# A hybrid decoder layer on eight cores: TensorE and VectorE work of the layer's middle put in another order

### Which function is being tuned?

```python
h = rms_norm(x, g_pre_mix)
rq, rk, rv, rg, aq, ak, av = split(h @ w_in)
# retention, in chunks of 128: inner = (q k^T * decay) v ; cross = (q * q_decay) @ state
ret = group_norm(inner + cross) * silu(rg)
# dilated attention: windows (128,1), (512,4), (2048,16), joined by their softmax sums
out = sum_i softmax(lse)_i * attention_i(aq, ak, av)
mix = concat([ret, out]) @ w_out
x = x + rms_norm(mix, g_post_mix)
h = rms_norm(x, g_pre_ffn)
f = (silu(h @ w_gate) * (h @ w_up)) @ w_down
x = x + rms_norm(f, g_post_ffn)
```

### Which lines change?

On TensorE, far scores are a function; groups 0 and 1 run before the two halves of the last `gather`, groups 2 and 3 after it. Far values and retention scores stand directly behind each other in two places, with the P_RV and P_GATE products cut at other points, and the first retention sums come two k-blocks of P_GATE earlier. On VectorE, the last pair of decayed retention scores comes ahead of the softmax weights; the split of P_OUT's two halves moves from before and between the first chunk's normalisation to behind it; far additions move up. No operation is added or removed.

```diff
--- before.py
+++ after.py
@@ -680,12 +680,11 @@
                     last = own(P_RQK, hT_own, "own_proj", a, a, half * KT // 2, (half + 1) * KT // 2)
                 if half == 0:
                     last.then_inc(S["rqk_half"], 1)
-            gather(CHUNKS - 1, 0)
-            gather(CHUNKS - 1, 1)
-
-            pe.wait_ge(S["kfar_loaded"], 32)
-            pe.wait_ge(S["near_sum"], PAIRS)
-            for g in range(DIL // 4):
+
+            def far_scores(g):
+                if g == 0:
+                    pe.wait_ge(S["kfar_loaded"], 32)
+                    pe.wait_ge(S["near_sum"], PAIRS)
                 if g >= 2:
                     pe.wait_ge(S["own_copied"], 1 + g)
                 for cl in range(4):
@@ -694,6 +693,13 @@
                         last = nc.tensor.matmul(ps[32 * p:32 * p + 32, FAR_BANK[g], cl * FAR:(cl + 1) * FAR], qz[:, p, :, r:OWN:DIL],
                                                 kT_far[:, :, r % QUADS, p * QUAD + r // QUADS * (P // DIL):p * QUAD + (r // QUADS + 1) * (P // DIL)], start=True, stop=True)
                 last.then_inc(S["f_done"], 1)
+
+            far_scores(0)
+            far_scores(1)
+            gather(CHUNKS - 1, 0)
+            gather(CHUNKS - 1, 1)
+            far_scores(2)
+            far_scores(3)
 
             def turn_qk(a):
                 pe.wait_ge(S["rqk_done"], a + 1)
@@ -770,21 +776,20 @@
             far_values(1)
             ret_scores((2, 3))
             pe.wait_ge(S["own_copied"], 5)
-            own(P_RV, hT_own, "own_proj", 1, RV_BANK, 0, 3)
+            own(P_RV, hT_own, "own_proj", 1, RV_BANK, 0, 6)
             far_values(2)
-            own(P_RV, hT_own, "own_proj", 1, RV_BANK, 3, 6)
             ret_scores((4, 5))
-            far_values(3)
             own(P_RV, hT_own, "own_proj", 1, RV_BANK, 6, KT)
             pe.wait_ge(S["f_out"], 1)
-            own(P_GATE, hT_own, "own_proj", 0, 2, 0, 4)
+            own(P_GATE, hT_own, "own_proj", 0, 2, 0, 1)
+            far_values(3)
             ret_scores((6, 7))
-            own(P_GATE, hT_own, "own_proj", 0, 2, 4, 6)
+            own(P_GATE, hT_own, "own_proj", 0, 2, 1, 4)
             pe.wait_ge(S["state_ready"], 1)
             pe.wait_ge(S["rs_used"], RET_HEADS)
             ret_sums(0, 0)
             ret_sums(0, 1)
-            own(P_GATE, hT_own, "own_proj", 0, 2, 6, KT)
+            own(P_GATE, hT_own, "own_proj", 0, 2, 4, KT)
             pe.wait_ge(S["own_copied"], 6)
             ret_sums(1, 0)
             ret_sums(1, 1)
@@ -1509,6 +1514,8 @@
             far_sums(2)
             decayed_scores((4, 5))
             far_sums(3)
+            wide = lambda t, a: t[:, a * 8:a * 8 + 8].unsqueeze(2).broadcast_to([P, HEADS, HD])
+            decayed_scores((6, 7))
             dve.wait_ge(S["m_exp"], 1)
             V.tensor_tensor(total, e_near, den, ALU.mult)
             then(V.tensor_tensor(ah(top), ah(e_far), far_den, ALU.mult))
@@ -1516,9 +1523,6 @@
             then(V.reciprocal(total, total))
             V.tensor_tensor(e_near, e_near, total, ALU.mult)
             then(V.tensor_tensor(e_far, e_far, total, ALU.mult))
-            wide = lambda t, a: t[:, a * 8:a * 8 + 8].unsqueeze(2).broadcast_to([P, HEADS, HD])
-            decayed_scores((6, 7))
-            split(2 * P_OUT)
 
             def centre(a):
                 dve.wait_ge(S["ro_done"], a + 1)
@@ -1563,17 +1567,18 @@
             centre(0)
             weigh_near(0)
             variance(0)
-            split(2 * P_OUT + 1)
-            normalise(0)
-            gate(0)
             dve.wait_ge(S["f_loaded"], 16 * QUADS)
             add_far(0)
             weigh_near(1)
+            normalise(0)
+            gate(0)
             centre(1)
+            split(2 * P_OUT)
             mix_low(0, [0])
+            split(2 * P_OUT + 1)
             variance(1)
+            mix_low(0, [1])
             add_far(1)
-            mix_low(0, [1])
             split(2 * P_OUT + 2)
             normalise(1)
             gate(1)
```

### What did one profiled run look like?

One profiled execution on the slowest core, in us unless ns is written; L12 is line 12 of the kernel. 1 busy time (PEld: TensorE's weight loads), 2 busy tenths in 40 slices (PEclk: granted clock), 3 DMA queues, 4 the chain that ended last, 5 costly groups with the idle time before them and its releaser, 6 DMA issues.

```text
span 565.7 us, 9468 instructions; the slowest of 8 cores (562.1 to 565.7 us)
## 1 busy us (share of the span) xinstructions
PE 552.0 (98%) x3788; PEld 465.9 (82%) x3788; DVE 329.1 (58%) x633; ACT 260.3 (46%) x415; POOL 18.5 (3%) x30
## 2 busy tenths in 40 slices
PE   7999999999999999999998999999999999999996
PEld 5778888888888888888887877787888888888884
DVE  4797432446543564444489638778856765555444
ACT  4778333333433243332465442575745555444241
POOL 0010000000000000000000002110000000000000
PEclk9999999999999999999999999999999999999999
DMA  7973543643544345432898815695797556676301
GB/s 206 331 255 77 157 134 85 222 135 119 150 132 134 97 144 141 131 119 65 257 349 268 251 52 174 137 321 229 229 304 268 200 200 220 236 260 242 112 20 74
DMA packets 47355, 102.30 MB, mean 181 GB/s; under 512 B 9936, under 2 KB 28624, under 8 KB 41424
## 3 DMA queue, kind: packets, MB, share of 16 engines
q1 hardware_dynamic: 37712, 96.27, 53.3%
q10 hardware_dynamic: 9600, 5.43, 3.4%
HBM read 86.46 MB, written 14.17 MB: 178 GB/s over the span
## 4 chain that ended last, share of the span: by engine, by line
PE 89%; DVE 4%; DMA 2%; issue 1%; SPq 1%; POOL 1%; ACT 0%; DVEq 0%; POOLq 0%
PE ps L525 77%; PE ps L560 7%; DMA raw_k<-in_k_tiles 2%; DVE ring L1326 2%; PE ps L605 1%; PE ps L579 1%; SPq L376 1%; PE ps L532 1%; PE ps L752 1%; POOL stat L1694 1%; PE ps L717 0%; PE ps L694 0%; SPq L372 0%; DVE near_out L1356 0%; PE ps L743 0%
## 5 line engine op out<-in xcount | busy, mean ns | idle before, releaser
L525 PE MATMUL ps<-ring,hT 128*128 128x512 f32 x672 | 157.5, 391 | 0.0
L525 PEld LDWEIGHTS ps<-ring,hT 128*128 128x128 f32 x672 | 124.5, 188 | 26.2 <-issue 0.7
L525 PE MATMUL ps<-ring,h2T 128*128 128x512 f32 x528 | 121.7, 389 | 0.3 <-DVE h2T L1587 0.3
L525 PEld LDWEIGHTS ps<-ring,h2T 128*128 128x128 f32 x528 | 99.0, 188 | 20.9 <-DVE h2T L1587 0.5
L525 PE MATMUL ps<-ring,hT_own 128*128 128x512 f32 x288 | 70.5, 397 | 5.5 <-DVE ring L1326 3.3
L881 ACT ACTIVATE ring<-raw,firsts 128x512 fp32r<-128x512 f32 x104 | 66.8, 713 | 5.0 <-DMA raw<-in_q_tiles 3.0
L525 PEld LDWEIGHTS ps<-ring,hT_own 128*128 128x128 f32 x288 | 53.0, 188 | 18.1 <-issue 6.7
L1260 DVE SCALAR_TENSOR_TENSOR ring<-raw,firsts,ring 128x512 fp32r<-128x512 f32 x96 | 65.2, 742 | 0.5 <-ACT ring L881 0.5
L525 PE MATMUL ps<-down_w,aT 128*128 128x512 f32 x264 | 61.7, 390 | 0.0
L525 PEld LDWEIGHTS ps<-down_w,aT 128*128 128x128 f32 x264 | 49.5, 188 | 10.3
L1181 ACT ACTIVATE silu<-ps,rstd 128x256 f32<-128x256 f32 x22 | 10.4, 474 | 70.8 <-PE ps L525 67.9
(11 more groups left out here) (184 smaller groups left out, 548.5 us busy)
## 6 DMA issues: line engine op xcount, KB each, us to landing
raw<-in_ffn_halves SPq DMA_DIRECT2D x20, 1024.0 KB, 6.9
down_raw<-in_down SPq DMA_DIRECT2D x11, 1024.0 KB, 9.7
xin<-in_x SPq DMA_DIRECT2D x16, 512.0 KB, 4.3
xT<-in_xT SPq DMA_DIRECT2D x14, 512.0 KB, 4.0
k_cols<-k_out SPq DMA_DIRECT2D x64, 64.0 KB, 1.8
raw<-in_out_halves SPq DMA_DIRECT2D x4, 1024.0 KB, 6.2
p_blocks<-p_block SPq DMA_DIRECT2D x8, 384.0 KB, 2.3
probT<-p_blocks SPq DMA_DIRECT2D x32, 96.0 KB, 2.8
```

What stands on the lines that cost most here:

```text
L525: last = nc.tensor.matmul(dst, stationary(s, k), moving(m, k), start=start and k == ks[0] and n == 0, stop=stop and k == ks[-1] and n == 2)
```

### How fast was the old version?

| | |
|---|---|
| time, median of 3 runs | 567.3 us (567.03 to 568.16) |
| the profiled execution's own time | 567.49 us |
| its span (slowest core, core 6) | 565.7 us |
| spans of cores 0 to 7 | 565.5, 562.2, 563.4, 562.8, 562.1, 565.3, 565.7, 563.8 us |
| mean granted TensorE clock, cores 0 to 7 | 0.995, 0.999, 0.999, 0.998, 1.000, 0.996, 0.999, 0.998 |
| busy: PE, PEld, DVE, ACT, POOL | 552.0, 465.9, 329.1, 260.3, 18.5 us |
| chain of waits, by engine | PE 89%, DVE 4%, DMA 2%, issue 1%, SPq 1%, POOL 1% |

### What happened to the run time?

New time over old: 1.0045, so close to no change.

The changed kernel takes 570.4 us (median of 9 runs) beside 567.5 us for the kernel before in the same rounds; the ratio is 1.0045, 95% interval 1.003 to 1.006. The change made the kernel slower, by about 2.5 us by the ratio (2.9 us between the medians). The few executions of either kernel in which one die ran at a lower clock throughout are left out of the ratio.

What follows compares the result with a forecast made beforehand. TensorE, busy 552.0 of 565.7 us, was taken as the bound, leaving few gaps to win. -1.9 + 0.4 = -1.5 us on core 6, some -3 on cores 0 and 5, about -2 overall: 565.3 us, range 563.5 to 567.5.

Steps and rivals of the forecast that it cites:

- The first step: Behind the far scores: long history products among them give instruction fetch time, shrinking the 2.17 us gap to about 0.3, -1.9 us on core 6.
- The second half of the claim: Behind the far scores' gap on core 0: the clock fell to 0.59 and 0.72, worth another 1.7 us.
- The second step: Output projection: later splits ready the first chunk about 1.4 us sooner, but delay P_OUT + 1's load; net +0.4 us.
- The strongest way to the other side: P_OUT + 1's loads land over 6 us after late start, TensorE waits 3 us, issue gap moves elsewhere: 568.8 us; slower 0.12.

### Why was the prediction wrong?

**What happened.** The change made the kernel slower, 570.4 us for 567.5 (ratio 1.0045, 1.003 to 1.006), because it put VectorE's splits of the output weights' first panel behind the first chunk's normalisation. A raw weight place is free only once its half is split, so the loads of the second panel were issued 8.0 us later than before (at 347 to 351 us of the span instead of 339 to 342), and TensorE waited 2.27 us in the mean for the first of them, with its clock lower behind the wait on most cores. With these two splits alone back in their old places the kernel took 565.7 us, 0.4% under before (ratio 0.996, 0.994 to 0.998). With the splits left late but the second panel loaded into places of its own, its second half only after the far attention rows that VectorE adds had landed, it took 565.8 us (ratio 0.998, 0.995 to 1.001), with no wait for that panel on any core. VectorE's new order alone, put on the kernel before, took 572.1 us.

**The forecast** was 565.3 us, with a range of 563.5 to 567.5: a gain of 1.9 us at the far scores, and 0.4 us given back at the output projection.

**The first step, the gap behind the far scores, was right in kind and too large in size.** Behind the 128 small matmuls of the far scores TensorE idled for nothing that the profile names; the forecast read this as instructions that come too slowly, and took 1.9 us from the slowest core's gap of 2.17 us. On that core the gap became 0.91 us. Over the eight cores the gap went from 1.60 to 0.53 us in the mean, so 1.07 us. The second half of the claim, that the lower clock behind the gap goes, held: on cores 0 and 5 the 12 matmuls there went from 4.4 to 2.9 us, 0.38 us as a mean over eight cores. These are 1.5 us a core where 1.7 had been forecast: that figure came from two stretches of which the first began inside the gap, where a low clock costs nothing. Alone, the far scores in two parts brought 566.5 us (ratio 0.998, 0.997 to 1.000).

The traces bear out that the gap is the fetching of instructions. DMA queue q8 carries them in packets of 16 KB, one every 7 to 22 us around there. On core 6 of the kernel before, with its gap of 2.17 us, such a packet started at 306.51 us and took 1.07; on core 1, with a gap of 0.95 us, it started at 303.11 us and took 1.02. In the DMA view (packets, MB, the packets' time as a share of 16 engines) the stretch from 306.4 to 306.6 us on core 6, then that from 303.0 to 303.2 us on core 1, have:

```profile
q8 instruction: 1, 0.02, 33.5%
```

```profile
q8 instruction: 1, 0.02, 32.0%
```

TensorE went on 1.3 us after the packet had landed on either core. In the profiled executions of all seven kernels, on each of the eight cores, it began the 12 matmuls behind the gap 1.2 to 1.6 us after this packet's landing, while the landing itself lay anywhere from 1.6 us ahead of the end of TensorE's work before the gap to 1.0 us behind it: the later the packet, the longer the gap. What makes the packet late was not tested; the runs show that the gap shrinks when long matmuls stand among the small ones. The Trainium skill, "Runtime: NRT & Kernel Launch", section "Instruction fetch mechanics", says that a sequencer fetches its instructions itself over a DMA queue, in blocks of 16 KiB or 256 instructions. The trace agrees: this queue has 30 packets of 0.49 MB together, 16 KB each, and 7,576 matmuls and weight loads over 30 are 253. The gap stands in a stretch with a DMA share of 1.0.

**The second step failed: the term for the second panel's late load.** The forecast saw the mechanism (late split, late load, copy, split, product) and made it 9.2 us from the first split's end to the product, then set the weights' arrival at 360.4 us, level with their use before, and the step's net at +0.4 us. Measured over the eight cores of the profiled execution:

| term | mean over cores, us |
|---|---|
| wait for the second panel's first half (1.60 to 2.79) | +2.27 |
| wait for its second half (0.96 and 2.22 on two cores) | +0.40 |
| lower clock behind these waits | +1.13 |
| two short waits at the mixed rows, gone | -0.95 |
| gap behind the far scores | -1.07 |
| lower clock behind that gap, gone | -0.38 |
| sum | +1.40 |

The stretch that holds all of this, from behind the own q/k projection to the steady feed-forward part, grew by 1.43 us in the mean (84.26 to 85.69). So the step's net was +2.85 us and not +0.4. Three things made the difference.

- The chain was 0.8 us longer than 9.2 us: 10.0 us in the mean, and on core 2, where the split ended at 350.84 and the product began at 361.38, 10.5 us. ScalarE could begin its copy only 5.0 to 6.2 us after the issue (mean 5.7), where a landing in 5 us had been taken. The kernel before had shown that very load to land 6.3 us after its issue on core 6.
- TensorE wanted the weights sooner. Without its two short waits it was ready for them 7.7 us after the split's end on every core. The forecast set their arrival level with their use before, at 360.5 us, though it had taken these waits of 0.36 and 0.63 us away; its own times give 8.3 us (351.2 to 359.5). That is 0.6 us.
- The clock, 1.1 us, was counted only where it would be won, behind the far scores, not where a new wait would lose it: behind the new wait 12 matmuls took 4.3 to 4.6 us instead of 3.0 on five of the eight cores, and on a sixth the loss came behind the second half.

The load of 6.3 us stands in the DMA view of core 6 of the kernel before, from 342 to 343 us:

```profile
raw<-in_out_halves SPq DMA_DIRECT2D x1, 1024.0 KB, 6.3
```

The forecast had begun from TensorE being busy for 552.0 of 565.7 us, so that the change could "only win back its few gaps"; it opened a new one that cost more than the gaps it closed. The metric is the slowest core, which the uneven waits and clock losses push further than the mean: in the profiled executions the slowest span grew by 2.3 us (565.7 to 568.0), the mean span by 1.4.

**The strongest way to the other side**, told with the forecast (loads land over 6 us after a late start, TensorE waits 3 us, 568.8 us), is what came in its main part: late loads and waits of up to 2.8 us. It had also taken the gap behind the far scores to move elsewhere, and that gap shrank. Slower had been given a chance of 0.12. Its time was too low, for the clock was left out of it too.

### What carries over to other kernels?

An instruction that is off the critical path may be what frees a buffer: before moving one later, follow what its semaphore releases (place, load, copy, split, product), and compare the whole chain with the time at which the bottleneck will want its end, with landing times read for that very load under the traffic of its stretch. Where a wait of about 2 us may open in front of TensorE, add the lower clock behind it to its price; here that added 1.13 us to waits of 2.67 us in the mean. If the late order is wanted, give the load a place of its own, and look at what it will run beside: issued too near the far rows' load it made VectorE wait up to 4.05 us for those.

### What did the runs show of the hardware that was not expected?

The lower clock did not follow from the length of a wait alone. Core 0 and core 4 of after had the same wait of 2.63 us in front of the same 12 matmuls (timelines of core 0, then of core 4, PE):

```profile
357.50 4.62 PE L525 MATMUL ps<-ring,mT 128*128 128x512 f32 x12 [2.63 <-DVE ring L1261]
```

```profile
357.58 3.02 PE L525 MATMUL ps<-ring,mT 128*128 128x512 f32 x12 [2.63 <-DVE ring L1261]
```

One ran them in 4.62 us, the other in 3.02. Behind the far scores of the kernel before, a gap of 2.05 us was followed by the lower clock on core 5 and one of 2.17 us was not on core 6. In all the runs the lower clock came behind waits of 1.77 to 4.11 us, and behind others of up to 2.63 us it did not. So the price of such a wait differs from core to core, and the slowest core, which is the metric, is likely to be one that paid it.
